# Norm seams of a two-layer mixer backbone: order of residual, squares and weight splitting, and the spread of 1/rms

### What does this kernel compute?

```python
def rms_norm(x, g):
    y = x * lax.rsqrt(jnp.mean(x * x, axis=-1, keepdims=True) + EPS)
    return y * g
# in each layer
h_l = rms_norm(x, g_norm1[layer]) * (1.0 + sc1_l) + sh1_l    # ctx likewise
m_c, m_l = token_mixers(h_c, h_l, ...)      # one wide projection, four branches, output projection
x = x + g1_l * m_l                                            # ctx likewise
h_l = rms_norm(x, g_norm2[layer]) * (1.0 + sc2_l) + sh2_l
x = x + g2_l * channel_mixer(h_l, ...)      # SwiGLU in layer 0, top-2-of-8 experts in layer 1
```

### What does the change do?

The mean squares get eps as the bias of ScalarE's root, read directly from `psB`. The spread takes the column of 1/rms, broadcast along the free axis, as the stationary side and the identity as the moving side; the diagonals go. In the output projections and in the second feed-forward part, residual update and squares come ahead of the splitting of weights, chunk by chunk; the mean squares of a unit's chunks stand in the middle of TensorE's next unit. The last split of the output projection of layer 0 and of its last down projection goes behind the norm on VectorE, and behind the squares on ScalarE. An unused root on one column calls for its table ahead of these stages. For odd chunks of the first three norms VectorE multiplies by 1/rms alone, ScalarE multiplies by the gain and adds the shift in place and rounds in a second step. The loop of down projections with squares is unrolled.

```diff
 # TensorE: spread
-                    last = mm(psB[:, 1, b * P:(b + 1) * P], ones[:], tmp[:, 1, b * P:(b + 1) * P])
+                    last = mm(psB[:, 1, b * P:(b + 1) * P], stat[:, 0, b:b + 1].broadcast_to([P, P]), ident[:])
 # TensorE: output projection
-                    pe.wait_ge(out_taken[l], u + 1)
+                    pe.wait_ge(out_taken[l], 2 * u + 2)
...
+                        if u and (j, k) == (1, 0):
+                            for c in (2 * u - 2, 2 * u - 1):
+                                mean_square(2 * l + 1, c, c % 2, T, c == 0, False)
...
-                    for c in range(max(2 * u - 2, 0), 2 * u if u < OUT_UNITS - 1 else KC):
-                        mean_square(2 * l + 1, c, c % 2, T, c == 0, c == KC - 1)
+                for c in (KC - 2, KC - 1):
+                    mean_square(2 * l + 1, c, c % 2, T, False, c == KC - 1)
 # ScalarE: norm
-                root(l * ROOTS + (NORM2 if second else NORM1), stat[:, 0, 0:T // P])
+                act.wait_ge(meansq, k * KC + KC)
+                f(stat[:, 0, 0:T // P], psB[:, 0, 0:T // P], ACT.Sqrt, bias=eps[:]).then_inc(root_ready, 1)
...
+                    if k < 2 * DEPTH - 1 and c % 2:
+                        for w in range(T // SEQ):
+                            part = slice(w * SEQ, (w + 1) * SEQ)
+                            last = f(hf[:, c, part], hf[:, c, part], ACT.Identity, scale=gsc[:, l, second, c, w:w + 1],
+                                     bias=mod[:, l, sh, c, w:w + 1])
+                        step(last)
+                        f(hhi[:, c, 0:T], hf[:, c, 0:T], ACT.Copy).then_inc(h_ready, 1)
+                        continue
 # ScalarE: second feed-forward part, down projections
+            def load_root():
+
+                f(stat[:, 2, 0:1], ones[:, 0:1], ACT.Sqrt)
...
-                        next_hi(i * 2 + (at_unit + (chunks + s)), s)
-                        if square_x:
+                        if square_x and (i, s) == (turns - 1, 1):
                             act.wait_ge(down_taken[1], i * 2 + (s + 3))
                             square(2, i * 2 + s, s, TOK, first)
+                        next_hi(i * 2 + (at_unit + (chunks + s)), s)
+                        if square_x and (i, s) != (turns - 1, 1):
+                            act.wait_ge(down_taken[1], i * 2 + (s + 3))
+                            square(2, i * 2 + s, s, TOK, first)
 # ScalarE: output projection
+                load_root()
                 for u in range(OUT_UNITS):
-
-                    if l == 0 or u < OUT_UNITS - 2:
+                    if l == 0 and u < OUT_UNITS - 1 or u < OUT_UNITS - 2:
                         next_hi(first_out[l] + u, u % 2)
-                    act.wait_ge(out_taken[l], u + 3)
                     for c in (2 * u, 2 * u + 1):
+                        act.wait_ge(out_taken[l], c + 5)
                         square(2 * l + 1, c, c % 2, T, u == 0)
+                    if l == 0 and u == OUT_UNITS - 1:
+                        next_hi(first_out[l] + u, u % 2)
 # VectorE: norm
-                dve.wait_ge(meansq, k * KC + KC)
-                V.tensor_scalar(rinv, psB[:, 0, 0:nb], EPS, None, ALU.add).then_inc(ms_ready, 1)
                 dve.wait_ge(root_ready, l * ROOTS + (NORM2 if second else NORM1) + 1)
-                step(V.reciprocal(rinv, rinv))
-                for b in range(nb):
-
-                    last = V.tensor_scalar(tmp[:, 1, b * P:(b + 1) * P], ident[:], stat[:, 0, b:b + 1], float(D), ALU.mult, ALU.mult)
-                last.then_inc(spread_ready, 1)
+                V.reciprocal(rinv, rinv).then_inc(spread_ready, 1)
...
+                    if k < 2 * DEPTH - 1 and c % 2:
+                        tt(hf[:, c, 0:T], xT[:, c, 0:T], psB[:, 1, 0:T], ALU.mult).then_inc(xn_ready, 1)
+                        return
...
+                    if k < 2 * DEPTH - 1 and c % 2:
+                        tt(hlo[:, c, 0:T], hf[:, c, 0:T], hhi[:, c, 0:T].bitcast(F32), ALU.subtract).then_inc(h_split, 1)
+                        return
...
-                for c in range(KC + 2):
-                    if c < KC:
-                        scaled(c)
-                    if c >= 2:
+                scaled(0)
+                scaled(1)
+                low(0)
+                for c in range(2, KC):
+                    scaled(c)
+                    if c >= 3:
                         low(c - 2)
+                low(KC - 2)
+                low(KC - 1)
 # VectorE: layer loop
                 norm(2 * l, TOK)
+                if l:
+                    next_lo(first_mix[1] - 1, 1)
...
-                def out_pair(i, more):
-                    for s in range(2):
-                        n = i * 2 + (first_out[l] + s)
-                        if more:
-                            next_lo(n, s)
-                        dve.wait_ge(w_used, n + 1)
-                        for j in range(2):
-                            last = add_to_x(l, G1, i * 4 + (2 * s + j), psA[:, 2 * s + j], T)
-                        last.then_inc(out_taken[l], 1)
...
+                for u in range(OUT_UNITS):
+                    n = first_out[l] + u
+                    dve.wait_ge(w_used, n + 1)
+                    for j in range(2):
+                        add_to_x(l, G1, 2 * u + j, psA[:, 2 * (u % 2) + j], T).then_inc(out_taken[l], 1)
+                    if u < OUT_UNITS - 1 - l:
+                        next_lo(n, u % 2)
                 norm(2 * l + 1, T)
                 if l == 0:
+                    next_lo(first_out[0] + OUT_UNITS - 1, 1)
                     for k, chunks in enumerate(FFN_PARTS):
+                        if k:
+                            scales(1, 0)
...
-                                next_lo(n, s)
                                 dve.wait_ge(w_used, n + 1)
                                 add_to_x(0, G2, i * 2 + s, psA[:, 2 * s], T).then_inc(down_taken[k], 1)
+                                if not (k and final and s):
+                                    next_lo(n, s)
```

More of the change, by code:

```diff
@@ L226, in build_program @@
         ones = sb("ones", [P, P])
+        eps = sb("eps", [P, 1])
         halves = sb("halves", [P, P])
@@ L964, in _ @@
                     last.then_inc(router_ready, 1)
-                    pe.wait_ge(out_taken[l], OUT_UNITS + 2)
+                    pe.wait_ge(out_taken[l], 2 * OUT_UNITS + 4)
                     for b in range(LBLK):
@@ L1203, in root @@
             def root(k, ap):
-                act.wait_ge(ms_ready, k + 1)
+                act.wait_ge(ms_ready, k // ROOTS * (ROOTS - 2) + k % ROOTS)
                 f(ap, ap, ACT.Sqrt).then_inc(root_ready, 1)
@@ L1268, in down_his @@
                 if square_x:
-                    pair(0, True, True)
-                with act.Fori(1 if square_x else 0, turns) as i:
-                    pair(i, square_x, False)
+                    load_root()
+                    for i in range(turns):
+                        pair(i, True, i == 0)
+                    return
+                with act.Fori(0, turns) as i:
+                    pair(i, False, False)
             for l in range(DEPTH):
@@ L1442, in _ @@
             V.memset(siluc[:], 0.0)
+            V.memset(eps[:], EPS)
             V.memset(ones[:], 1.0 / D).then_inc(ones_set, 1)
@@ L1446, in _ @@
                 dve.sem_inc(proj_taken[l], NBR)
-                dve.sem_inc(out_taken[l], 2)
+                dve.sem_inc(out_taken[l], 4)
             for k in range(3):
@@ L1893, in _ @@
                         dve.wait_ge(down_taken[k], KC + 2)
-                    scales(1, 0)
                     continue
```

### What does the profiler show before the change?

The page is one execution under the profiler, slowest core; times in us unless marked ns, Lnnn a source line. Parts: engine busy times, 40 slices in busy tenths (PEclk is TensorE's granted clock), DMA queues, the critical chain, the costliest instruction groups (busy, mean ns, idle before and its releaser), DMA issues.

```text
span 1826.2 us, 29195 instructions
## 1 busy us (share of the span) xinstructions
PE 1735.8 (95%) x11162; PEld 1520.9 (83%) x11162; DVE 1087.7 (60%) x1520; ACT 833.8 (46%) x1122; POOL 24.8 (1%) x47
## 2 busy tenths in 40 slices
PE   5999899999989999999979899997999999999997
PEld 3888578888868877787768779997999999999996
DVE  3646546334544333434355556654888988988886
ACT  4322553222233331222342364334777777777773
POOL 0000000000000000000000000000000000000000
PEclk8899999999989999999989999996999999999998
DMA  8555103332323326432636305544899999999994
GB/s 305 197 208 210 45 1 93 111 97 93 93 70 122 107 70 226 147 108 64 224 129 234 119 1 164 171 134 139 296 324 323 348 318 323 344 322 321 342 326 163
DMA packets 288281, 339.24 MB, mean 186 GB/s; under 512 B 12960, under 2 KB 266424, under 8 KB 282048
## 3 DMA queue, kind: packets, MB, share of 16 engines
q1 hardware_dynamic: 280496, 295.24, 49.9%
q0 software_dynamic: 5920, 42.47, 6.3%
q10 hardware_dynamic: 1776, 0.27, 0.1%
HBM read 336.89 MB, written 1.05 MB: 185 GB/s over the span
## 4 chain that ended last, share of the span: by engine, by line
PE 91%; DVE 5%; ACT 3%; issue 1%; DMA 0%; SPq 0%; DVEq 0%; ACTq 0%
PE psA L571 67%; PE psB L571 21%; PE psB L701 1%; DVE wlo L1428 1%; PE psA L1039 1%; DVE hf L1527 1%; ACT whi L1152 1%; ACT L1152 1%; DVE tmp L1428 0%; DMA xrows<-ctx 0%; DVE hlo L1540 0%; PE psA L621 0%; PE psB L654 0%; ACT expT L1152 0%; DVE mix L1428 0%
## 5 line engine op out<-in xcount | busy, mean ns | idle before, releaser
L1428 DVE TENSOR_TENSOR wlo<-raw,whi 128x1024 fp32r<-128x1024 f32 x212 | 250.1, 1222 | 504.8 <-ACT whi L1152 504.5
L1152 ACT ACTIVATE whi<-raw 128x1024 fp32r<-128x1024 f32 x212 | 212.9, 1052 | 613.6 <-PE psA L571 562.4
L1428 DVE TENSOR_TENSOR elo<-eraw,ehi 128x1024 fp32r<-128x1024 f32 x336 | 398.6, 1221 | 76.8 <-ACT ehi L1152 75.8
L1152 ACT ACTIVATE ehi<-eraw 128x1024 fp32r<-128x1024 f32 x336 | 343.3, 1055 | 109.3 <-PE psB L571 66.3
L571 PE MATMUL psA<-hhi,whi 128*128 128x512 f32 (+1 forms) x864 | 310.9, 360 | 5.4 <-DVE hlo L1540 3.4
L571 PE MATMUL psA<-hlo,whi 128*128 128x512 f32 (+1 forms) x864 | 309.7, 358 | 0.0
L571 PE MATMUL psA<-hhi,wlo 128*128 128x512 f32 (+1 forms) x864 | 309.5, 358 | 0.0
L571 PE MATMUL psA<-ehi,ghi 128*128 128x256 f32 x896 | 257.5, 287 | 0.4 <-ACT glo L1152 0.4
L571 PE MATMUL psA<-elo,ghi 128*128 128x256 f32 x896 | 254.0, 284 | 0.0
L571 PE MATMUL psA<-ehi,glo 128*128 128x256 f32 x896 | 254.0, 283 | 0.0
L571 PEld LDWEIGHTS psA<-hhi,whi 128*128 128x128 f32 x864 | 163.6, 189 | 30.2 <-issue 3.7
(11 more groups left out here) (243 smaller groups left out, 2477.8 us busy)
## 6 DMA issues: line engine op xcount, KB each, us to landing
eraw<-moe_w SPq DMA_DIRECT2D x336, 512.0 KB, 5.4
raw<-w_in SPq DMA_DIRECT2D x104, 512.0 KB, 4.7
raw<-ffn_w SPq DMA_DIRECT2D x60, 512.0 KB, 4.5
modmix<-w_mod POOLq DMA_DIRECT2D x24, 1024.0 KB, 5.7
modffn<-w_mod POOLq DMA_DIRECT2D x16, 1024.0 KB, 6.2
modfirst<-w_mod SPq DMA_DIRECT2D x8, 1024.0 KB, 16.6
raw<-w_branch SPq DMA_DIRECT2D x16, 512.0 KB, 4.4
raw<-w_out SPq DMA_DIRECT2D x16, 512.0 KB, 4.3
```

Of the source, the lines that this page charges most:

```text
L1152: return nc.scalar.activation(out, in_, func, **k)
L1428: return V.tensor_tensor(out, a, b, op)
```

### How fast was the old version?

| | |
|---|---|
| median of 3 runs | 1835.81 us (1835.72 to 1838.62) |
| the profiled execution: its time, its span | 1827.97 us, 1826.2 us |
| TensorE busy | 1735.8 us (95%) |
| VectorE busy | 1087.7 us (60%) |
| ScalarE busy | 833.8 us (46%) |
| mean granted TensorE clock | 0.966 |
| chain that ended last, by engine | PE 91%, DVE 5%, ACT 3%, issue 1% |

### Did it help?

The edit saved 0.85% of the run time.

| | before | after |
|---|---|---|
| median, first comparison | 1835.76 us (4 runs, 1831.86 to 1838.62) | 1819.48 us (4 runs, 1818.28 to 1822.24) |
| ratio, 95% interval | | 0.9915 [0.9893, 0.9936] |
| median, second comparison | 1830.91 us (18 runs) | 1820.48 us (7 runs, 1816.45 to 1822.28) |
| ratio, 95% interval | | 0.9935 [0.9912, 0.9958] |
| the profiled execution: its time, its span | 1827.97 us, 1826.2 us | 1819.06 us, 1817.2 us |

(In the second comparison one timing of the kernel before, 4372.15 us, is an outlier that the ratio leaves out; without it the median is 1830.55 us.) The changed kernel is faster: by 16.3 us at first, by 10.4 us in the medians of the second comparison. The profiled spans differ by only 9.0 us. Much of what follows is about these three numbers.

A forecast was written before the change was run, and what follows sets the result against it. TensorE, busy for 95% of the span, was taken as the bound, so only its waits at the four norms could shrink. 6.6 + 3.8 + 1.5 + 1.6 = 13.5 us saved gave 1822.3 us; predicted 1822 us, range 1816 to 1828.

The forecast's parts named there:

- Residual update and squares ahead of the weight splitting: Norm behind layer 0's output projection: update starts at once, by 525.5 us, scaling near 532.2 instead of 538.44, 6.2 us earlier.
- the alternating chunks: Same norm of layer 0: the shorter start of the alternating scaling brings about 0.4 us more, 6.6 us in all.
- The same at layer 1's first norm: The same order puts the scaling near 931.6 instead of 936.01 us, 4.4 us earlier; alternating chunks 0.5; net 3.8 us.
- the deferred low part: Layer 1's first norm: 2.36 us of splitting behind the norm, TensorE with about 1.3 us of work left; 1.1 us lost.
- The first norm: Four diagonals (0.88 us) and the addition of eps leave VectorE's unbroken line, alternating chunks start sooner: 1.6 us.
- The last norm: The 1.28 us table load that held the root until 1239.99 us goes ahead of the stage, diagonals go too: 1.5 us.
- The failed step: Output projections: last unit's end in layer 0 kept near 525.4 us, with no term for mean squares moved into it.
- a microsecond or two either way: TensorE's clock, differing behind a shorter pause, moves the result by this much; called more likely than the slower case.

### Why was the prediction right, and where it was not?

The main cause: at each norm TensorE must wait for a chain of residual update, squares, mean squares, root, reciprocal, spread and scaling, and the change shortens that chain. From the end of the last unit, marked by the first operation that it releases, to TensorE's next product it takes 9.6 instead of 16.4 us behind layer 0's output projection, 8.9 instead of 13.9 at layer 1's first norm, 5.8 instead of 6.75 at the last one, and 1.87 us less at the first (20.54 to 18.67 us from ScalarE's first step on the decays). That is 14.6 us. About 5.1 us come back as longer stages between the norms, so the norms are worth 9.6 to about 10 us of the measured 16.3 (first comparison) or 10.4 to 11.9 us (second).

Two kernels with one half of the change each bear this out. The one with the new order alone was 4.4 us faster than the kernel before by the ratio (0.9976; 2.4 to 6.6 us), the one with the new inside of the norm alone 6.8 us (0.9963; 3.5 to 9.9 us). With intervals as wide as these, that the two add up to nearly the 11.9 us of the whole proves little. In the traces the norms and the stages between them give the order alone 1.7 us and the inside alone 4.8 us, 3 us less than both together, mostly because of the table load told of below.

Step by step, with what the forecast said:

- Residual update and squares ahead of the weight splitting were to bring the scaling behind layer 0's output projection 6.2 us forward, and the alternating chunks 0.4 us more, 6.6 us in all. The distance fell by 6.8 us; with the alternation left out it was 0.5 us longer. Right in mechanism and size.
- The same at layer 1's first norm, 4.9 us less 1.1 us for the deferred low part. The distance fell by 5.0 us, and TensorE then waited 1.29 us for that low part. Net 3.7 us, forecast 3.8. Right, the price too, though the whole input projection up to the attention's first product grew by 1.55 us (103.2 instead of 101.7 us), which makes it 3.5.
- The first norm, 1.6 us: 1.87 us. Right.
- The last norm, 1.5 us for the table load of 1.28 us and the diagonals: 0.92 us. The load did leave the path, but before the change it had run beside the mean squares and held the root only 0.3 us longer than they and eps did. With the inside of the norm alone the root came 0.5 us sooner behind the update (load and eps) and the spread another 0.45 us (diagonals); the new order adds 0.4 us, since the last square starts sooner. So the spread stands 2.59 instead of 3.92 us behind the update, 1.33 us sooner: near the forecast's size, with the terms otherwise divided. It then took 1.13 us where the kernel before had taken 0.71 us. That is TensorE's clock, which was granted at 0.55 of full speed in this stretch and at 0.97 before: in two kernels with the same code at this norm (all chunks in the old form; mean squares put back behind the unit) the spread took 0.71 us at a clock of 1.00 and the whole distance fell by 1.33 us, while the diagonals took 1.23 us at 0.50 in the kernel with the order alone. And 0.88 us was lost in the projection stage ahead of this norm, so that the two together brought next to nothing.
- The failed step, in both output projections: the forecast took the end of the last unit as unchanged and gave the mean squares that move into it no term. One group of them had run in TensorE's waiting time behind the last unit; now it runs inside that unit and costs 1.85 us in layer 0 and 0.88 us in layer 1. With the group put back behind the last unit, the distance to the next product stayed (9.67 against 9.62 us) and VectorE's idle time across the unit fell from 8.80 to 6.95 us. That is 2.7 us the change leaves unused.
- A term of under 1 us was also missed: TensorE's first feed-forward unit ran 12 products at the clock's lower level (0.43 us apart) instead of 8 (0.23 us apart afterwards), 0.8 us given back. The forecast had left the clock as "a microsecond or two either way", behind a shorter pause. That the shorter pause does it isn't shown: with the inside of the norm alone the pause was 15.3 us and this feed-forward part took 384.0 us from first to last product, as in the changed kernel (10.1 and 384.0 us); with the mean squares put back the pause was 10.1 us and the part took 383.1 us, as in the kernel before (16.8 and 383.2 us).

Each kernel has two traces. The table divides them, from ScalarE's first step on the decays (which leaves the setup out) to the end, and says by how many us a stretch grew or shrank with the change. A norm runs from the start of the last product ahead of it to the start of the first behind it.

| stretch | first pair | second pair |
|---|---|---|
| the four norms | -14.6 | -15.0 |
| the two output projections | +2.7 | +2.7 |
| layer 1's input projection | +1.55 | +1.55 |
| layer 0's feed-forward part (clock) | +0.8 | +0.6 |
| layer 0's input projection and the attention steps behind it | -2.8 | -0.1 |
| layer 1's attention | -1.5 | -1.5 |
| router | -0.8 | -0.8 |
| all the rest | +0.4 | +0.2 |
| together | -14.3 | -12.2 |

The first four rows hold the terms of the forecast and what it missed: 9.6 us in the first pair and about 10 in the second, where 13.5 us were forecast. That the forecast time of 1822 us came near 1819.48 us all the same is luck. The saving was forecast nearly 4 us too large. It was taken off 1835.8 us, which is 5 us above the median of the kernel before in the second comparison (1830.91 us; that kernel takes 1827 to 1839 us from execution to execution). And stretches that no term of the forecast touched gave another 4.7 us in the first pair and 2.2 us in the second. These errors nearly cancel.

These stretches differ with TensorE's clock. The router's takes 17.8 us at a granted clock of 0.50 before and 17.0 us at 0.60 after. In the step of layer 1's attention between the first product of `turnedB` and the spread of the exponentials the work is the same in all kernels. Before, then after, then with all chunks in the old form:

```profile
1041.04:1052.96 11.92, 8.14 (x37) 5.44 (x37) 4.05 (x10) 3.72 (x6) 0.00 (x0) 0.75 0.28 85
```

```profile
1034.10:1044.80 10.70, 6.92 (x36) 4.24 (x37) 4.05 (x10) 3.72 (x6) 0.00 (x0) 0.83 0.30 95
```

```profile
1038.17:1050.17 12.00, 8.21 (x36) 5.51 (x37) 4.06 (x10) 3.71 (x6) 0.00 (x0) 0.74 0.27 84
```

VectorE and ScalarE are busy for the same time in all three (the third and fourth number behind the length), TensorE is busy longer where the granted clock (third from the end) is lower. Both traces of the kernel before show 11.9 us at 0.75 here, both of the changed one 10.7 us at 0.83; but the kernel with all chunks in the old form, which has the new order too, shows 12.0 us at 0.74. In layer 0 the same step took 10.68 us at 0.83 in one trace of the kernel before and 9.03 us at 1.00 in the other. So this gain isn't bound to the new order as such, and in layer 0 it comes and goes without any change. Whether the change brings it about, by the point in time at which these steps come, isn't settled: no run isolated it.

The 9.0 us between the two first spans is too little for the opposite reason: the setup of the changed kernel's trace was 5.34 us longer, because the clock fell earlier in it. In a second trace of each kernel, unchanged, ScalarE's first step on the decays came at 33.74 us instead of 36.59 with the changed kernel, and at 32.95 instead of 31.25 with the kernel before. The setup is no price of the change. That this differs by execution agrees with the Trainium skill, "TensorE: Matmul & The Clock Gate", under Part 1, which says that the number of slow products at a start varies between runs of one kernel.

That at the norm behind layer 0's output projection the early table load pays only with the new order is shown by the halves: the order alone saves 4.0 us, the inside alone 1.5 us, both 6.8 us, and in the kernel with the order alone the load of 1.28 us stands between conversion and root. At the last norm it pays little in either order, as the load held the root there for only 0.3 to 0.4 us beyond the mean squares and eps. The Trainium skill, "ScalarE activation tables: per-element evaluation and per-set limits", section "What a function is on this engine", puts a change of table set at 1283 ns; the traces agree (1.28 us).

### What carries over to other kernels?

At a seam where one engine waits for a chain, put the chain's own work first and the preparation of later work behind it, then check what the shorter chain uncovers: here a table load of 1.28 us that had been hidden, and a deferred split that held the second unit for 1.29 us. When work is moved out of a waiting time and into a busy unit, count it: 1.85 us of mean squares were free behind the unit and cost their full length inside it. And before a difference of two spans is explained, compare distances between events within each trace; at the norms they came back within about 0.3 us where whole executions of one kernel differed by 11 us. Look at the granted clock of the stretch too: at layer 1's first norm, where the kernel with the mean squares put back has the same code as the changed one, the distance was 8.4 instead of 9.3 us, as its spread ran at a clock of 1.00 and took 1.16 instead of 2.08 us.

### What did the runs show of the hardware?

The mean granted clock goes with the time of one and the same kernel: of the kernel before, most executions at 0.968 took about 1828 us and those at 0.961 about 1838 us. Part of that spread is the setup, where the clock fell at another point in each trace and ScalarE's first dependent step moved between 31.25 and 36.65 us.

A small product group costs by the clock that it meets: the spread's four products for 256 tokens took 0.71 us at a granted clock of 0.97 to 1.00 and 1.23 us at 0.50, its eight for 512 tokens 1.16 us at 1.00 and 2.08 us at 0.50. With the identity moving over a broadcast column or with diagonals, the time at one level was the same.

A table load of 1.28 us costs its length only where ScalarE is what the path waits for: behind layer 0's output projection it was hidden behind the mean squares in the old order and stood in full ahead of the root in the new one.
